# Gate product of the last mixer in three rounded passes, and another order on ScalarE in the expert rows

### What does this kernel compute?

```python
h = rms_norm(x, attn_norm_g[i])
q, k, v, qi, ki, wi, glu_in, gates = jnp.split(h @ w_in[i], _split_points(), axis=-1)
y_att = dsa_attention(q, k, v, qi, ki, wi, rel_bias) @ w_att_out[i]
y_conv = conformer_conv(glu_in, conv_w[i], conv_b[i], conv_ln_g[i], conv_ln_b[i], w_conv_out[i])
g = jax.nn.sigmoid(gates + b_gate[i]).reshape(B, S, N_BRANCH, D)
mixed = g[:, :, 0, :] * y_att + g[:, :, 1, :] * y_conv
x = x + mixed @ w_out[i]
h2 = rms_norm(x, ffn_norm_g[i])
x = x + peer(h2, w_peer_q[i], peer_sub_keys[i], peer_u[i], peer_v[i])
# in peer, for each block of 128 tokens, with 128 chosen experts et and gates gt of each token:
u, v = expert_u[et], expert_v[et]
act = jax.nn.gelu(jnp.einsum('tnd,td->tn', u, xt)) * gt
out = jnp.einsum('tn,tnd->td', act, v)
```

### What does the change do?

The gate weights join the split products. Each gate unit begins with its bias for both tiles as one matmul of 512 columns a tile, and then runs `wide` on its two halves. ScalarE and VectorE get eight more copies and remainders, placed between their other work. On VectorE the second half of the convolution (channels from 2 on) moves behind the rest: all but three of its taps now come after the last probabilities. In the expert layer the first GELU comes later on ScalarE, ahead of the sixth key scores; the first tile's sum is read at the start of step 5; and in step 4 eight diagonals are written ahead of that tile's square.

```diff
-WIDE = ("a_v", "a_o", "a_out", "b_v", "qkv", "out")
+WIDE = ("a_v", "a_o", "a_out", "b_v", "qkv", "gates", "out")
...
 # ScalarE
                     for a in range(2):
+                        if a == 1:
+                            split_one("gates", 0, 0)
...
+            split_one("gates", 0, 1)
+            split("gates", 1)
             gate_sigmoid(0)
+            split("gates", 2)
+            gate_sigmoid(1)
             exponentials(0)
-            for nb in (1, 2):
-                gate_sigmoid(nb)
+            split("gates", 3)
+            gate_sigmoid(2)
             exponentials(1)
             gate_sigmoid(3)
...
                 elif e == 5:
                     gate_exp(1)
-                    expert_gelu(0)
...
             for q in range(SLICES, STEPS):
+                if q == 6:
+                    expert_gelu(0)
                 sub_scores(q)
...
                 if q == SLICES:
+                    spread(q, 0, DIAGS)
                     embed_square(0)
-                spread(q)
+                    spread(q, DIAGS)
+                else:
+                    spread(q)
...
 # TensorE, gate_product
+                for t in range(TT):
+                    nc.tensor.matmul(G[:, b % 2, t, :], ones[0:1, :], bgrow[0:1, 512 * nb:512 * nb + 512],
+                                     start=True, stop=False)
                 for half in range(2):
-                    h, c0 = RAW["gates", 2 * nb + half], 512 * nb + 256 * half
-                    w = raw(h)
-                    for t in range(TT):
-                        dst = G[:, b % 2, t, 256 * half:256 * (half + 1)]
-                        nc.tensor.matmul(dst, ones[0:1, :], bgrow[0:1, c0:c0 + 256], start=True, stop=False)
-                        ins = product(dst, lambda k: hT[:, k, t * P:(t + 1) * P], lambda k: w[:, k, :], False)
-                    ins.then_inc(raw_free[h % RING], 1)
+                    h = RAW["gates", 2 * nb + half]
+                    pe.wait_ge(raw_free[h % RING], h // RING + 1)
+                    wide(b, SPLIT0["gates"] + 2 * nb + half, 4 * half, lambda t, k: hTh[:, k, t * P:(t + 1) * P],
+                         lambda t, k: hTl[:, k, t * P:(t + 1) * P], False, half == 1).then_inc(split_used, 1)
...
 # VectorE
+            split_one("gates", 0, 0)      # ahead of the queries' and keys' normalisation
...
+            split_one("gates", 0, 1)      # behind it
...
-            for _ in range(TOPK // 8):
+            for r in range(TOPK // 8):
+                if r == TOPK // 16:
+                    split_one("gates", 1, 0)
...
-            conv(0, 12, TAPS)
-            conv(2, 0, 4)
+            split_one("gates", 1, 1)
+            conv(0, 12, 17)
+            split_one("gates", 2, 0)
+            conv(0, 17, 22)
...
             softmax(0)
-            conv(2, 4, 9)
+            split_one("gates", 2, 1)
+            conv(0, 22, 24)
             normalise(0)
-            conv(2, 9, 17)
+            conv(0, 24, 28)
             probabilities(0)
+            split_one("gates", 3, 0)
...
                 if r == 0:
-                    conv(2, 17, 21)
+                    conv(0, 28, TAPS)
             softmax(1)
-            conv(2, 21, 25)
+            split_one("gates", 3, 1)
+            conv(2, 0, 3)
             normalise(1)
-            conv(2, 25, TAPS)
             probabilities(1)
+            conv(2, 3, TAPS)
...
+                if q == SLICES + 1:
+                    peer_done(0)
                 for n in range(SLICE):
                     if n in (0, 8, 16) and q + 1 < STEPS:
                         choose(q + 1, n // 8)
-                    if (q, n) == (5, 4):
-                        peer_done(0)
```

More of the change, by code:

```diff
@@ L53 @@
 SPLIT = ("a_qk", "a_v", "a_o", "a_out", "up0", "down0", "b_u", "b_v", "b_out", "up1", "down1", "qi", "qkv", "glu",
-         "out")
-WIDE = ("a_v", "a_o", "a_out", "b_v", "qkv", "out")
+         "gates", "out")
+WIDE = ("a_v", "a_o", "a_out", "b_v", "qkv", "gates", "out")
 LONG = {"down0": 4, "down1": 4, "b_out": 2}
@@ L827, in expert_gelu, with spread @@
                 nc.scalar.activation(actv[:, t, n], dots[:, t, n], ACT.Gelu_apprx_tanh).then_inc(sem("gelu"), 1)
-            def spread(q):
+            def spread(q, first=0, last=SLICE):
                 t, s = divmod(q, SLICES)
                 act.wait_ge(sem("weighted"), q + 1)
-                for n in range(s * SLICE, (s + 1) * SLICE):
+                for n in range(s * SLICE + first, s * SLICE + last):
                     if not by_pe((1, t, n)):
@@ L2312, in _ @@
                         choose(q + 1, n // 8)
-                    if (q, n) == (5, 4):
-                        peer_done(0)
-                    elif (q, n) == (5, 12):
+                    if (q, n) == (5, 12):
                         embed_norm(0)
```

### What does the profiler show before the change?

How to read it: one execution, slowest core, us unless ns; L and a number is a source line. 1 busy time by engine, 2 the same in 40 slices (tenths; PEclk the granted TensorE clock), 3 DMA queues, 4 the chain that set the end, 5 groups by cost and what they waited for, 6 DMA issues and landing times. The chain is left out here.

```text
span 1782.8 us, 19978 instructions
## 1 busy us (share of the span) xinstructions
PE 1558.8 (87%) x7959; PEld 1105.7 (62%) x7959; DVE 1063.1 (60%) x1837; ACT 513.0 (29%) x684; POOL 505.2 (28%) x555
## 2 busy tenths in 40 slices
PE   4999999999998999998999999297778777987787
PEld 4878789888977899888876589232222223442234
DVE  3345764545448565444696659866675666675453
ACT  3340343434433445333412221122211112212111
POOL 2000000000000000000000006377777776777771
PEclk8999999999999999998999999599999998999999
DMA  9667754456555645554432348999999999999994
GB/s 366 229 245 279 264 182 142 165 189 255 193 226 219 218 166 186 185 192 139 156 110 83 118 171 360 406 357 417 418 418 418 418 418 358 417 418 418 419 418 165
DMA packets 114886, 486.80 MB, mean 273 GB/s; under 512 B 12152, under 2 KB 12320, under 8 KB 98544
## 3 DMA queue, kind: packets, MB, share of 16 engines
q0 software_dynamic: 77200, 282.18, 39.4%
q1 hardware_dynamic: 37600, 203.44, 31.8%
HBM read 484.51 MB, written 1.06 MB: 272 GB/s over the span
## 5 line engine op out<-in xcount | busy, mean ns | idle before, releaser
L1528 DVE TENSOR_TENSOR wlo<-ring,whi 128x2048 fp32r<-128x2048 f32 x120 | 275.1, 2292 | 316.2 <-ACT whi L539 315.9
L539 ACT ACTIVATE whi<-ring 128x2048 fp32r<-128x2048 f32 x120 | 229.4, 1911 | 376.4 <-PE G L910 177.6
L1440 PE MATMUL M<-late,cB 128*128 128x512 f32 x480 | 231.7, 612 | 43.1 <-DMA late<-in_peer_v,mod 43.1
L2247 DVE SCALAR_TENSOR_TENSOR late<-late,G 128x1024 f32<-128x1024 f32 x128 | 154.4, 1220 | 99.4 <-DMA late<-in_peer_u,mod 99.3
L1440 PEld LDWEIGHTS M<-late,cB 128*128 128x128 f32 x480 | 83.8, 189 | 188.6 <-DMA late<-in_peer_v,mod 118.4
L839 ACT ACTIVATE cB<-consts,mod 128x128 f32<-128x128 f32 x240 | 90.2, 398 | 351.9 <-PE M L1440 348.8
L1440 PE MATMUL M<-mod,cB 128*128 128x512 f32 x240 | 121.8, 637 | 40.2 <-DMA mod<-in_peer_v,mod 25.7
L517 POOL DMA_INDIRECT late<-in_peer_u,mod x128 | 121.9, 953 | 42.0 <-issue 35.4
L517 POOL DMA_INDIRECT late<-in_peer_v,mod x128 | 121.2, 947 | 40.2 <-issue 29.6
L900 PE MATMUL G<-hTh,whi 128*128 128x256 f32 x760 | 110.3, 289 | 8.9 <-ACT mod L634 8.9
L1440 PEld LDWEIGHTS M<-mod,cB 128*128 128x128 f32 x240 | 43.5, 198 | 115.5 <-DMA mod<-in_peer_v,mod 63.8
(11 more groups left out here) (392 smaller groups left out, 2493.6 us busy)
## 6 DMA issues: line engine op xcount, KB each, us to landing
ring<-in_wpack SPq DMA_DIRECT2D x188, 1024.0 KB, 5.3
late<-in_wpack SPq DMA_DIRECT2D x4, 1024.0 KB, 20.8
mod<-in_ada_b POOLq DMA_DIRECT2D x4, 512.0 KB, 9.7
arena<-in_norm_g POOLq DMA_DIRECT2D x4, 512.0 KB, 8.0
late<-in_peer_u,mod POOLq DMA_INDIRECT x128, 8.4
late<-in_peer_v,mod POOLq DMA_INDIRECT x128, 8.4
xs<-in_x SPq DMA_DIRECT2D x1, 1024.0 KB, 13.2
arena<-in_wsT POOLq DMA_DIRECT2D x1, 1024.0 KB, 8.1
```

What stands on the lines that cost most here:

```text
L539: nc.scalar.activation(whi[:, q % 2, :], ring[:, raw % RING, :], ACT.Copy).then_inc(hi_done, 1)
L1440: ins = nc.tensor.matmul(M[:, nb, :], diags[:, k % DIAGS, :], rowbufs[g % GBUF][:, nb, :], start=(n == 0), stop=(n == NSEL - 1))
L1528: V.tensor_tensor(wlo[:, q % 2, :], ring[:, raw % RING, :], whi[:, q % 2, :].bitcast(F32), ALU.subtract).then_inc(raw_free[raw % RING], 1)
L2247: V.scalar_tensor_tensor(out=row, in0=row, scalar=1.0, in1=G[:, t, :, :], op0=ALU.mult, op1=ALU.mult, accum_out=dots[:, t, n:n + 1]).then_ ...
```

### How long did it take before?

| what | value |
|---|---|
| time, median of 3 runs | 1782.84 us (1781.38 to 1784.84) |
| time of the profiled execution | 1784.59 us |
| its span | 1782.8 us |
| granted TensorE clock, mean | 0.966 |
| PE / DVE / ACT / POOL busy | 1558.8 / 1063.1 / 513.0 / 505.2 us |
| DMA | 486.80 MB, mean 273 GB/s |
| `wlo` remainders on VectorE, x120 | 275.1 us |
| `whi` copies on ScalarE, x120 | 229.4 us |

### What was predicted before the run?

TensorE, with VectorE close behind, was taken to bound the last mixer, and the DMA queues the expert rows. About 16 us lost in the mixer, about 13 us back: about 3 us slower, 1785.5 us, range 1774 to 1793.

### Faster or slower?

The edit cost 1.2% of the run time.

The changed kernel takes 1801.5 us (median of 8 runs, 1798.54 to 1804.6) against 1781.0 us before on the same chip (8 runs): a ratio of 1.0116, 95% interval 1.0103 to 1.0129. It is slower by 20.5 us. The profiled execution took 1803.3 us; its span is 1801.5 us, its mean granted TensorE clock 0.958 (0.966 before).

The account below looks back on a forecast made before the run.

Parts of the forecast that it names:

- Some 16 us of waits: Last mixer, VectorE: waits for logits and turned probabilities, some 16 us, keep its idle time from being all filled.
- the eight remainders, 18.3 us: Last mixer, VectorE: eight new remainders of 2.29 us each, against 15 us idle up to 980 and about 6 more.
- now last on VectorE: End of the mixer: the convolution ends about 13 us later, near 1010, and TensorE stands idle before it.
- All four gate units in 51 us, 17 us of TensorE freed: Last mixer, TensorE: three rounded passes take a unit to about 12.7 us, four from 68 to 51 us, freeing some 17.
- charged the lower clock once: After TensorE's idle time before the convolution's end: clock 0.50, whose slow return adds 2 to 3 us.
- The expert rows give back about 13 us: Expert rows: DMA slices at 357 and 358 GB/s lose 6.5 us each; both nearly fill, about 13 us back.
- The direction: Whole kernel: about 3 us slower; chances faster 0.25, same 0.33, slower 0.42.
- The mixer's loss: Last mixer: the change there costs about 16 us, including the clock's slow return.

### Why was the prediction wrong?

The forecast was 1785.5 us, at most 1793 us; the changed kernel took 1801.5 us. The main cause of the measured 20.5 us is the convolution's new place. With 28 of the 31 taps of its second half behind the last probabilities, VectorE runs 22.2 us of convolution with hardly any other work beside it, and TensorE idles for 19.3 us until the last tap. Moving it alone, with the gate product left in f32, cost 21.2 us over the kernel with only the expert rows changed (1792.92 against 1771.68 us). Putting it back alone, with the gate product in three passes, took the ratio to the kernel before from 1.0116 to 1.0022, about 17 us.

- **"Some 16 us of waits" on VectorE.** This step failed. The prediction set the eight remainders, 18.3 us, and 16 us of waits against about 21 us of idle time, and let the taps end near 1010 us, 13 us late. The remainders cost what was said, 2.29 us each. But VectorE waited 31.6 us, and the last tap came at 1025.2 us. With 31.6 in place of 16 the same sum gives 28.9 us, and the turns behind the taps did start 29.0 us late. The waits had been 21.1 us before, with the convolution there to fill gaps. With the convolution moved and the gate product in f32, at full clock, they were 40.0 us; with the convolution in its former place and the gate product in three passes, 20.6 us. The prediction counted waits for logits and turned probabilities only. The split added one for a rounded copy of ScalarE, 7.2 us, which stayed with the convolution back (7.1 us); a kernel with that remainder later on VectorE was not tried.
- **The convolution "now last on VectorE".** The prediction named this and the idle TensorE behind it, but priced them through VectorE's sum of work, as if the place were neutral. With the gate product in f32 VectorE has no more work than before, and the place alone cost 21.2 us. What a late block costs is what it no longer fills earlier.
- **"All four gate units in 51 us, 17 us of TensorE freed".** This failed too. The units took 67.0 us against 68.1 us before. The count of matmuls was right: in a kernel with the convolution back and matmuls of no use in TensorE's idle stretches, one unit that stayed at full clock took 13.1 us. Four such units would take 52.4 us; of the 14.6 us more, 2.1 us were a wait in the first unit and the rest the lower clock. The granted clock fell from 1.00 to 0.50, that is from 2.4 to 1.2 GHz, in each of the four units or just ahead of them. Ahead of the second unit it fell while TensorE stood waiting 6.6 us for VectorE; in the third it fell while TensorE was busy. In the second unit the bias took 3.78 us instead of 1.98, and the first three groups of four matmuls 2.08, 1.91 and 1.91 us instead of 1.07. The prediction charged the lower clock once, 2 to 3 us behind the long idle time at the end, where it is small: matmuls of no use, put into TensorE's idle stretches all over the mixer of the changed kernel, won about 12 us (ratio 1.0047 instead of 1.0116), of which only 1.4 us came behind the taps. The Trainium skill, page "TensorE: Matmul & The Clock Gate", section "Part 1: The HAM clock gate", says that 1.2 GHz is the default state and that activity releases the throttle; the trace agrees where the clock fell in the 6.6 us without work, and differs in the third unit, where it fell without an idle stretch.
- **The expert rows give back about 13 us.** Right: 10.9 us with the expert rows changed alone (ratio 0.9936), and 12.9 us between the first gather and the end in the full change. Both slices of low traffic, 357 and 358 GB/s, are at 418 or so.
- **The direction** was forecast as slower, by 3 us. The mixer's loss was put at 16 us and measured at about 31 us (the first gather starts 31.6 us later); nearly all of the difference lies there. Of those 31 us the convolution's place is 17 to 21, and the gate split 11 to 14 (ratio 1.0116 against 1.0055 with the convolution moved; 1786.0 against 1771.7 us with it in place). How the latter divides between the remainders on VectorE, the wait for the rounded copy and the clock was only partly settled: matmuls of no use in TensorE's idle stretches, with the convolution in place, won some 5 us of it, and did not keep the clock up everywhere.

### What carries over to other kernels?

Work that is needed only later belongs where its engine would wait; before moving it to the end, read from the trace which waits it fills, because they come back as idle time. When an engine's products are made cheaper by having another engine prepare their operands, list the new waits, those for a free buffer too, and price the matmuls at both clock levels: here the lower clock took about 12.5 of the 15.7 us that the four units would have saved. A gain elsewhere hides such a loss, so time the parts of a change alone.

### What did the runs show of the hardware that was not expected?

The clock also fell without an idle stretch next to it. In the changed kernel TensorE was busy from 945 to 958 us: on logits, half of whose matmuls have 64 rows, on a bias with one row from 951.75 us, and on the three passes from 953.66 us. The windows give:

```profile
945.00:948.00 3.00, 3.00 (x16) 2.07 (x15) 3.00 (x8) 2.75 (x2) 0.00 (x0) 1.00 1.00 325
...
952.00:954.00 2.00, 2.00 (x6) 0.71 (x6) 1.97 (x2) 0.00 (x0) 0.00 (x0) 1.00 0.00 0
954.00:956.00 2.00, 2.00 (x6) 1.55 (x5) 1.97 (x3) 1.42 (x7) 0.00 (x0) 0.52 0.05 12
956.00:958.00 2.00, 2.00 (x7) 1.59 (x6) 2.00 (x5) 1.77 (x10) 0.00 (x0) 0.62 0.09 25
```

TensorE's busy time, the first behind the length of the window, fills each row, and the clock, the third number from the end, goes from 1.00 to 0.52. Before the change the same logits were followed by bias matmuls of 256 columns between f32 products, and the clock stayed at 1.00.

The kernel with the convolution moved and matmuls of no use in TensorE's idle stretches shows it again. In its third unit the bias begins at 948.30 us and ends near 950.2 us:

```profile
948.00:950.00 2.00, 2.00 (x6) 0.84 (x6) 1.56 (x2) 0.00 (x0) 0.00 (x0) 1.00 0.00 0
950.00:952.00 2.00, 2.00 (x6) 1.40 (x6) 1.97 (x3) 0.87 (x5) 0.00 (x0) 0.59 0.01 4
```

There the clock fell right behind the one-row bias in the second and fourth units too, with no wait between the bias and the passes. It did not in the last unit of the kernel with the convolution back and such matmuls, whose first four matmuls behind the bias took 1.20 us. So part of the lower clock is not explained by TensorE's waiting. Whether the one-row bias at the head of a unit is the cause was not tried; a kernel with its bias in another form would tell.
